# The decode sample's page scores move from GpSimd to VectorE in a hybrid decoder layer on eight cores

## The chip, the cores and the metric

The kernel runs on the eight cores of one Trainium2 chip. Each core has its own TensorE (matmuls), VectorE, ScalarE and GpSimd (the three that work on elements), SyncE, which issues most transfers, and an on-chip memory of 128 partitions. The cores exchange nothing: each computes 256 positions of the prompt and one sample of the batch. The metric is the time of one execution on the device in microseconds, of the slowest core.

## The reference

One layer of a decoder: a norm, an input projection, a gated linear recurrence (RG-LRU) beside a differential attention, an output projection, a feed-forward network and a gated layer input. Prompt (2048 positions) and samples (8, one new position each, 512 past positions in a paged cache) share the weights. What the change touches is the attention of the sample:

```python
k_past = cache_k[i][page_table].reshape(db, n_pages * PAGE_SIZE, ATT_HEADS, 2 * ATT_HD)
# _diff_attend, for the sample's one query (q1, q2) over past and new keys
def probs(q, k):
    s = jnp.einsum('bqhd,bkhd->bhqk', q.astype(jnp.float32), k.astype(jnp.float32)) * scale
    return jax.nn.softmax(jnp.where(mask, s, NEG_INF), axis=-1)
w = probs(q1, k1) - lam * probs(q2, k2)
return jnp.einsum('bhqk,bkhe->bqhe', w, v.astype(jnp.float32))
```

There are four heads of two components of 64 elements each. So for each of the 512 past positions eight scores are wanted, each a product of 64 elements with a query and their sum.

## The kernel before

The program has three parts behind each other: `project` (the projections and the recurrence for all 2050 columns, since each core needs all keys and values before its own positions), `attend` and `feed`. Every engine has its own list of instructions, written out by hand, and works through it strictly in order; semaphores join the lists. There is no scheduler. Matmuls at full precision are three products of a high and a low half, so weights and keys are split: ScalarE makes the high half (`keys_hi`, `split_hi`), the low half is the difference (`keys_lo` on GpSimd for heads 1 to 3, `split_lo` on VectorE).

`attend` handles eight units, two tiles of 128 queries for each of four heads (`u // TILES` is the head). For one unit TensorE computes scores in two halves of 1024 keys into two PSUM tiles, `scores_ps`, one for each component; a half can be computed only when VectorE has taken the half before. VectorE's `masked(u, half, c)` adds the mask and keeps the maximum; `maximum` and ScalarE's `exponentials` follow; `combine(u, half)` forms the difference of the two softmaxes in `weights` (in the profile `softmax_difference`); TensorE turns it (`turned`), ScalarE copies it (`weights_T`), and TensorE multiplies with the values (`out_ps`). The step `s` of the loop on VectorE has `maximum(s)`, `ratios(s - 1)`, and then for each half `combine(s - 1, half)` and `masked(s + 1, half, 0)` and `(s + 1, half, 1)`. The loop's step is called unit s below.

The sample runs beside that, by hand-placed calls `sample(i)`. Its query row lies in `q_row` (`sample_queries_row`, made by ScalarE in unit 0, semaphore `s_act`). GpSimd fetches the four pages of keys and then the four of values by indirect transfers, each partition one row of 512 floats (`pages_k`, semaphore `pk_in`, 16 counts for each page). The page scores are formed from `pages_k` times `q_row` in `prod` (`page_products`, 128x2048) and the sums of 64 in `s_tok` (`page_scores`, 128x32). TensorE turns them in `sample(5)` behind unit 4, and waits for `s_pool` there. `Chain`, called `link` in the code, lets an engine wait for its own instruction before the next one starts.

## Time and profile before

| | us |
|---|---|
| three runs | 769.58, 753.48, 749.17; median 753.48 |
| profiled execution | 747.6 |
| its spans, cores 0 to 7 | 739.3, 745.8, 741.8, 740.4, 739.8, 743.0, 744.7, 741.9 |
| busy on core 1: PE, DVE, ACT, POOL | 684.5 (92%), 500.4 (67%), 419.8 (56%), 92.9 (12%) |
| chain that ended last, shares | PE 66%; DVE 18%; ACT 8%; DMA 4%; POOL 1% |

The profile shows one execution; times on the page are of core 1, the slowest. PE is TensorE, DVE VectorE, ACT ScalarE, POOL GpSimd. L1140 is line 1140 of the kernel. The attention takes about 354 to 475 us of the span. "Granted clock" or PEclk is the share of its full clock (2.4 GHz) that TensorE was allowed; at 0.50 it runs at 1.2 GHz. The chain that ended last leads back from the last instruction, at each step to what released it.

### The profile page before, as it was taken

How to read it: one execution, taken by the hardware profiler on the slowest of the kernel's cores; microseconds unless marked ns; L12 is line 12 of the kernel's file. 1: busy time of each engine (PE TensorE's matmuls, PEld its weight loads, DVE VectorE, ACT ScalarE, POOL GpSimd, SP SyncE). 2: the span in 40 equal slices, each digit the busy share in tenths (PEclk: the TensorE clock that was granted, in tenths of full speed). 3: DMA queues.
4: the chain of work that ended last, by engine and by line, in shares of the span. 5: the costliest groups of instructions: out<-in, count | busy, mean ns of one | idle time of the engine just before them, and what ended most of it. 6: DMA issues, size and time to landing. Idle time of an engine off the chain costs nothing.

```text
span 745.8 us, 11231 instructions; the slowest of 8 cores (739.3 to 745.8 us)
## 1 busy us (share of the span) xinstructions
PE 684.5 (92%) x4482; PEld 636.5 (85%) x4482; DVE 500.4 (67%) x745; ACT 419.8 (56%) x637; POOL 92.9 (12%) x50
## 2 busy tenths in 40 slices
PE   3999899999999999979688899969999999999993
PEld 0879798998998998979467789959999999999893
DVE  3879973955865774682489783467777677644764
ACT  5598359439529618723477786445444544544462
POOL 0025303003003000001168300003000000000110
PEclk8899999999999999999699899998999999999998
DMA  8900380283271157335884021242555555665421
GB/s 228 332 10 1 46 130 40 46 120 134 46 96 75 34 62 176 91 53 164 200 239 167 1 85 58 61 152 85 170 172 196 176 192 174 211 209 177 135 85 58
DMA packets 31428, 91.15 MB, mean 122 GB/s; under 512 B 4688, under 2 KB 12112, under 8 KB 30480
## 3 DMA queue, kind: packets, MB, share of 16 engines
q1 hardware_dynamic: 30736, 88.33, 43.5%
q0 software_dynamic: 640, 2.10, 0.8%
q8 instruction: 36, 0.59, 0.3%
q14 instruction: 16, 0.13, 0.1%
HBM read 78.71 MB, written 10.53 MB: 120 GB/s over the span
## 4 chain that ended last, share of the span: by engine, by line
PE 66%; DVE 18%; ACT 8%; DMA 4%; issue 3%; POOL 1%; SPq 1%; POOLq 0%; ACTq 0%; DVEq 0%
PE acc L168 27%; PE scores_ps L168 18%; PE turned L168 10%; PE scores_ps L1238 3%; PE out_ps L1269 3%; DMA x<-x 3%; DVE scores L1120 2%; DVE weights L289 2%; PE turned L1248 2%; PE gates L833 2%; DVE x L652 2%; ACT weights L283 1%; DVE normed L658 1%; DVE softmax_difference L1140 1%; DVE states L696 1%
## 5 line engine op out<-in xcount | busy, mean ns | idle before, releaser
L168 PEld LDWEIGHTS acc<-normed,weights_kept 128*128 128x128 f32 x1056 | 191.2, 191 | 20.1 <-issue 5.6
L168 PE MATMUL acc<-normed,weights_kept 128*128 128x410 f32 (+1 forms) x1056 | 200.5, 349 | 7.5 <-DVE weights_kept L289 4.2
L289 DVE TENSOR_TENSOR weights<-weights_raw,weights 128x1024 fp32r<-128x1024 f32 x80 | 100.4, 1257 | 74.8 <-ACT weights L283 74.5
L168 PE MATMUL acc<-normed,weights 128*128 128x410 f32 (+1 forms) x576 | 106.8, 345 | 6.9 <-DVE normed L658 6.6
L168 PEld LDWEIGHTS acc<-normed,weights 128*128 128x128 f32 x576 | 103.3, 193 | 11.2 <-issue 7.2
L283 ACT ACTIVATE weights<-weights_raw 128x1024 fp32r<-128x1024 f32 x80 | 84.0, 1051 | 34.1 <-PE scores_ps L168 15.3
L168 PE MATMUL scores_ps<-normed_own,weights 128*128 128x258 f32 x768 | 93.7, 282 | 0.0
L168 PEld LDWEIGHTS scores_ps<-normed_own,weights 128*128 128x128 f32 x768 | 92.6, 189 | 0.1
L168 PE MATMUL turned<-normed_own,weights 128*128 128x258 f32 x480 | 63.1, 291 | 4.9 <-DVE normed_own L1605 3.5
L168 PEld LDWEIGHTS turned<-normed_own,weights 128*128 128x128 f32 x480 | 61.0, 197 | 7.0 <-issue 3.2
L1120 DVE CUSTOM_DVE_ANT_0 scores<-scores_ps,mask 128x1024 f32<-128x1024 f32 x32 | 37.9, 1222 | 25.1 <-PE scores_ps L1238 24.2
L168 PE MATMUL scores_ps<-feed_forward,weights 128*128 128x258 f32 x396 | 48.0, 283 | 0.7 <-DVE feed_forward L1618 0.7
L168 PEld LDWEIGHTS scores_ps<-feed_forward,weights 128*128 128x128 f32 x396 | 47.6, 189 | 0.9 <-DVE feed_forward L1618 0.9
L512 POOL TENSOR_TENSOR squares<-squares 128x1640 f32<-128x1640 f32 (+1 forms) x8 | 23.5, 2938 | 187.7 <-ACT squares L538 187.4
L1516 ACT ACTIVATE feed_forward_f<-gate_normed 128x258 f32<-128x258 f32 x22 | 9.3, 421 | 65.0 <-DVE gate_normed L1629 65.0
L1238 PE MATMUL scores_ps<-keys_split,queries 64*128 64x512 f32 x192 | 32.0, 473 | 11.3 <-DVE chunk_maxima L1120 9.1
L665 DVE SCALAR_TENSOR_TENSOR convolved<-xl_behind_its_past,small_constants,convolved 128x410 f32<-128x410 f32 x60 | 38.8, 646 | 2.1
L557 ACT ACTIVATE xl_behind_its_past<-acc 128x410 f32<-128x410 f32 x20 | 10.3, 513 | 52.1 <-PE acc L168 52.0
L1016 ACT ACTIVATE scores<-scores,minus_maximum 128x2048 f32<-128x2048 f32 x16 | 32.0, 2001 | 11.7 <-DVE minus_maximum L1128 11.7
L1269 PEld LDWEIGHTS out_ps<-values,weights_T 128*128 128x128 f32 x256 | 33.5, 211 | 3.6 <-issue 3.1
L1238 PEld LDWEIGHTS scores_ps<-keys_split,queries 64*128 64x128 f32 x192 | 20.5, 218 | 18.6 <-DVE chunk_maxima L1120 7.6
L652 DVE SCALAR_TENSOR_TENSOR x<-x,small_constants,rstd 128x410 f32<-128x410 f32 x40 | 25.0, 692 | 16.8 <-ACT rstd L544 16.6
(244 smaller groups left out, 947.1 us busy)
## 6 DMA issues: line engine op xcount, KB each, us to landing
weights_raw<-weights SPq DMA_DIRECT2D x80, 512.0 KB, 3.7
weights_kept_raw<-weights SPq DMA_DIRECT2D x24, 512.0 KB, 12.7
x<-x SPq DMA_DIRECT2D x20, 410.0 KB, 13.5
scratch_vT<-v_columns SPq DMA_DIRECT2D x20, 205.0 KB, 6.0
scratch_kT<-k_columns SPq DMA_DIRECT2D x5, 820.0 KB, 12.8
keys<-scratch_kT SPq DMA_DIRECT2D x3, 1024.0 KB, 7.2
values_T<-scratch_vT SPq DMA_DIRECT2D x3, 1024.0 KB, 12.1
rope_tables<-rope SPq DMA_DIRECT2D x5, 410.0 KB, 13.7
```

Of the source, the lines that this page charges most:

```text
L168: ins = nc.tensor.matmul(out, lhs(k, a), rhs(k, b), start=first and k == 0 and i == 0, stop=last and k == n - 1 and i == 2)
L283: nc.scalar.activation(kept_slot(n)[:, 0], raw[n % RAWS][:], ACT.Copy).then_inc(w_hi, 1)
L289: nc.vector.tensor_tensor(w[:, 1], whole, w[:, 0].bitcast(F32), ALU.subtract).then_inc(w_lo, 1)
L512: nc.gpsimd.tensor_tensor(a[:, 0:half], a[:, 0:half], a[:, half:2 * half], ALU.add).then_inc(halved, 1)
L652: ins = V.scalar_tensor_tensor(x[g % 2][:, k], x[g % 2][:, k], gain[:, k:k + 1], rstd[:], ALU.mult, ALU.mult)
L665: link(V.scalar_tensor_tensor(y, xpad[:, c, j:j + G], conv_w[:, c, j:j + 1], y, ALU.mult, ALU.add))
L833: ins = T.matmul(gate_ps[h][:, 0:G], gate_w[rows, c], xc[rows, (LC * g + c) % XC], start=True, stop=True)
L1016: A.activation(prob[u % 2][:, c], prob[u % 2][:, c], ACT.Exp, bias=nm[:, u % 2, c:c + 1], scale=QSCALE, accum_out=ls[:, u % 2, c:c + 1]).t ...
L1120: V.tensor_tensor_reduce(out=prob[u % 2][:, c, k], in0=s_ps[c][:], in1=mask[:, km], scale=1.0, scalar=-BIG, op0=ALU.add, op1=ALU.max, accu ...
L1238: ins = T.matmul(s_ps[c][:, 512 * n:512 * n + 512], qq[rows, a, h, t * P:t * P + P], kk[rows, b, half * 1024 + 512 * n:half * 1024 + 512 * ...
L1248: ins = T.transpose(wt_ps[n % 2][:, j * P:j * P + P], src[:, (4 * key[2] + j) * P:(4 * key[2] + j + 1) * P], ident[:])
L1269: ins = T.matmul(o_ps, wT[:, part, j * P:j * P + P], vv[:, t], start=t == 0, stop=t == KEYS - 1)
```

## The change

GpSimd no longer has `page_scores()`: behind its gathers stand only the four `keys_lo` of heads 2 and 3. VectorE takes two products, each of two pages (128x1024), in unit 2, one behind each half's masks, and two sums, each 128x1024 into 16 numbers a partition, in the same places of unit 3. The first product waits for all four gathers and the query row; each product is a link of VectorE's chain. Each sum counts `s_pool` up, so TensorE waits for 2 instead of 1.

```diff
@@ attend_gpsimd
-            def page_scores():
-                pool.wait_ge(pk_in, 16 * PAGES)
-                pool.wait_ge(s_act, 1)
-                row = q_row[:].rearrange("p (o n) -> p o n", o=1).broadcast_to([P, PAGES, HEADS * P])
-                nc.gpsimd.tensor_tensor(prod[:], pages_k[:], row, ALU.mult).then_inc(s_steps, 1)
-                t = prod[:].rearrange("p j (c d) -> p (j c) d", d=HD)
...
-                    nc.gpsimd.tensor_tensor(t[:, :, 0:n], t[:, :, 0:n], t[:, :, n:2 * n], ALU.add).then_inc(s_steps, 1)
...
-                nc.gpsimd.tensor_tensor(s_tok[:], t[:, :, 0], t[:, :, 1], ALU.add).then_inc(s_pool, 1)
...
             keys_lo(2, 1)
-            page_scores()
             keys_lo(3, 0)
@@ attend_vector
+            def page_products(half):
+                j = slice(PAGES // 2 * half, PAGES // 2 * half + PAGES // 2)
+                if half == 0:
+                    dve.wait_ge(pk_in, 16 * PAGES)
+                    dve.wait_ge(s_act, 1)
+                row = q_row[:].rearrange("p (o n) -> p o n", o=1).broadcast_to([P, PAGES // 2, HEADS * P])
+                link(V.tensor_tensor(prod[:, j], pages_k[:, j], row, ALU.mult))
+
+            def page_sums(half):
+                j = slice(PAGES // 2 * half, PAGES // 2 * half + PAGES // 2)
+                c = slice(PAGES // 2 * COMP * half, PAGES // 2 * COMP * (half + 1))
+                V.reduce_sum(s_tok[:, c], prod[:, j].rearrange("p j (c d) -> p (j c) d", d=HD), axis=AX).then_inc(s_pool, 1)
...
                         masked(s + 1, half, 1)
+                    if s == 2:
+                        page_products(half)
+                    if s == 3:
+                        page_sums(half)
@@ attend_tensor
-                    pe.wait_ge(s_pool, 1)
+                    pe.wait_ge(s_pool, 2)
```

VectorE in unit 2, before, from the second mask of the first half to the maximum of unit 3. `ISA scores_114,...` is a `masked`, `softmax_difference` a `combine`, `weights_70` a `split_lo`:

```order
L1120 ISA scores_114,chunk_maxima<-scores_ps,mask 128x1024
L1120 ISA chunk_maxima 128x1
L1140 SCALAR_TENSOR_TENSOR softmax_difference<-scores_114,ratio 128x1024
L1120 ISA scores_114,chunk_maxima<-scores_ps,mask 128x1024
L1120 ISA chunk_maxima 128x1
L1120 ISA scores_114,chunk_maxima<-scores_ps,mask 128x1024
L1120 ISA chunk_maxima 128x1
L289 TENSOR_TENSOR weights_70<-weights_kept_raw_86,weights_70 128x1024
L1125 TENSOR_REDUCE maximum<-chunk_maxima 128x2
```

And now (the lines' numbers have moved by 18):

```order
L1102 ISA scores_114,chunk_maxima<-scores_ps,mask 128x1024
L1102 ISA chunk_maxima 128x1
L1130 TENSOR_TENSOR page_products<-pages_k,sample_queries_row 128x1024
L1122 SCALAR_TENSOR_TENSOR softmax_difference<-scores_114,ratio 128x1024
L1102 ISA scores_114,chunk_maxima<-scores_ps,mask 128x1024
L1102 ISA chunk_maxima 128x1
L1102 ISA scores_114,chunk_maxima<-scores_ps,mask 128x1024
L1102 ISA chunk_maxima 128x1
L1130 TENSOR_TENSOR page_products<-pages_k,sample_queries_row 128x1024
L289 TENSOR_TENSOR weights_70<-weights_kept_raw_86,weights_70 128x1024
L1107 TENSOR_REDUCE maximum<-chunk_maxima 128x2
```

One product now stands ahead of `combine(1, 1)` and of the masks of unit 3's second half, the other ahead of the split. VectorE in unit 3 now, the same stretch a unit later, with a sum in each place:

```order
L1102 ISA scores_113,chunk_maxima<-scores_ps,mask 128x1024
L1102 ISA chunk_maxima 128x1
L1135 TENSOR_REDUCE page_scores<-page_products 128x16
L1122 SCALAR_TENSOR_TENSOR softmax_difference<-scores_113,ratio 128x1024
L1102 ISA scores_113,chunk_maxima<-scores_ps,mask 128x1024
L1102 ISA chunk_maxima 128x1
L1102 ISA scores_113,chunk_maxima<-scores_ps,mask 128x1024
L1102 ISA chunk_maxima 128x1
L1135 TENSOR_REDUCE page_scores<-page_products 128x16
L289 TENSOR_TENSOR weights_71<-weights_kept_raw_87,weights_71 128x1024
L1140 COPY sample_stats<-sample_ps 8x1
```

The sums stand ahead of `combine(2, 1)` and of the split; before, nothing stood there. GpSimd before, from the low halves of head 1's keys on:

```order
L971 TENSOR_TENSOR keys_split<-keys,keys_split 128x1024 x2
L995 DMA pages_k<-cache_k,page_rows 128x512 x4
L997 DMA pages_v<-cache_v,page_rows 128x512 x4
L971 TENSOR_TENSOR keys_split<-keys,keys_split 128x1024 x2
L979 TENSOR_TENSOR page_products<-pages_k,sample_queries_row 128x2048
L985 TENSOR_TENSOR page_products<-page_products 128x32x32
L985 TENSOR_TENSOR page_products<-page_products 128x32x16
L985 TENSOR_TENSOR page_products<-page_products 128x32x8
L985 TENSOR_TENSOR page_products<-page_products 128x32x4
L985 TENSOR_TENSOR page_products<-page_products 128x32x2
L989 TENSOR_TENSOR page_scores<-page_products 128x32
L971 TENSOR_TENSOR keys_split<-keys,keys_split 128x1024 x2
```

And now:

```order
L971 TENSOR_TENSOR keys_split<-keys,keys_split 128x1024 x2
L978 DMA pages_k<-cache_k,page_rows 128x512 x4
L980 DMA pages_v<-cache_v,page_rows 128x512 x4
L971 TENSOR_TENSOR keys_split<-keys,keys_split 128x1024 x4
L1453 TENSOR_TENSOR squares_residual<-squares_residual 128x1032
L1453 TENSOR_TENSOR squares_residual<-squares_residual 128x516
```

The seven instructions between the low halves of head 2 and those of head 3 are gone (the last two rows belong to `feed`); the gathers stand where they stood.

## Rows read from the trace of the kernel before

**Rows 1.** The cores: span and mean granted TensorE clock of each.
```profile
core 1: 745.8 us, clock 0.963
...
core 6: 744.7 us, clock 0.965
```

**Rows 2.** Timeline of GpSimd, core 1: start us, us, engine, line, what.
```profile
384.08 0.95 POOL L995 DMA_INDIRECT pages_k<-cache_k,page_rows  x1 [0.27 <-issue]
...
391.56 2.39 POOL L971 TENSOR_TENSOR keys_split<-keys,keys_split 128x1024 fp32r<-128x1024 f32 x1 [1.06 <-ACT keys_split L1012]
396.93 2.38 POOL L971 TENSOR_TENSOR keys_split<-keys,keys_split 128x1024 fp32r<-128x1024 f32 x1 [2.98 <-ACT keys_split L1012]
399.27 4.55 POOL L979 TENSOR_TENSOR page_products<-pages_k,sample_queries_row 128x2048 f32<-128x2048 f32 x1
403.90 7.17 POOL L985 TENSOR_TENSOR page_products<-page_products 128x1024 f32<-128x1024 f32 x5
411.14 1.10 POOL L989 TENSOR_TENSOR page_scores<-page_products 128x32 f32<-128x32 f32 x1
```

**Rows 3.** Timeline of VectorE, core 1, same columns.
```profile
389.68 1.28 DVE L1140 SCALAR_TENSOR_TENSOR softmax_difference<-scores,ratio 128x1024 f32<-128x1024 f32 x1
...
393.80 1.23 DVE L289 TENSOR_TENSOR weights<-weights_kept_raw,weights 128x1024 fp32r<-128x1024 f32 x1
...
399.38 5.53 DVE L1140 SCALAR_TENSOR_TENSOR softmax_difference<-scores,ratio 128x1024 f32<-128x1024 f32 x1
...
407.35 2.23 DVE L289 TENSOR_TENSOR weights<-weights_kept_raw,weights 128x1024 fp32r<-128x1024 f32 x1
...
410.75 1.40 DVE L1140 SCALAR_TENSOR_TENSOR softmax_difference<-scores,ratio 128x1024 f32<-128x1024 f32 x1
```

**Rows 4.** Timeline of TensorE, core 1; in brackets idle time before and its releaser.
```profile
407.48 1.66 PE L1238 MATMUL scores_ps<-keys_split,queries 64*128 64x512 f32 x12 [1.43 <-DVE chunk_maxima L1120]
409.07 2.05 PE L1269 MATMUL out_ps<-values,weights_T 128*128 128x128 f32 x16
412.20 1.09 PE L1248 MATMUL turned<-identity,softmax_difference 128*128 128x128 f32 x8 [1.08 <-DVE softmax_difference L1140]
414.72 2.93 PE L1238 MATMUL scores_ps<-keys_split,queries 64*128 64x512 f32 x12 [1.43 <-DVE chunk_maxima L1120]
417.58 3.62 PE L1269 MATMUL out_ps<-values,weights_T 128*128 128x128 f32 x16
```

**Rows 5.** Windows of core 1, one of core 3; PEclk third from last.
```profile
409.60:421.10 11.50, 8.99 (x51) 7.52 (x50) 9.43 (x16) 6.27 (x8) 5.50 (x5) 0.70 0.00 0
421.10:432.80 11.70, 11.70 (x99) 10.01 (x98) 8.72 (x18) 9.69 (x16) 2.38 (x1) 1.00 0.01 1
...
409.60:421.10 11.50, 10.00 (x82) 8.39 (x83) 10.55 (x19) 9.19 (x16) 5.37 (x3) 1.00 0.01 1
```

**Rows 6.** Timeline of VectorE, core 1: the one sizeable sum.
```profile
431.86 0.67 DVE L1148 TENSOR_REDUCE sample_stats<-sample_ps 8x1 f32<-8x512 f32 x1
```

**Rows 7.** Fourth gather's landing and the slot: core 1, core 2, core 5.
```profile
DMA to landing us min/median/max: 9.4/9.4/9.4
...
383.44 1.15 POOL L995 DMA_INDIRECT pages_k<-cache_k,page_rows  x1 [0.30 <-issue]
...
DMA to landing us min/median/max: 11.2/11.2/11.2
...
388.12 1.28 DVE L1140 SCALAR_TENSOR_TENSOR softmax_difference<-scores,ratio 128x1024 f32<-128x1024 f32 x1
...
380.29 0.95 POOL L995 DMA_INDIRECT pages_k<-cache_k,page_rows  x1 [0.27 <-issue]
...
390.68 1.28 DVE L1140 SCALAR_TENSOR_TENSOR softmax_difference<-scores,ratio 128x1024 f32<-128x1024 f32 x1
```

**Rows 8.** Timeline of ScalarE, core 1, behind unit 1's turned weights.
```profile
395.25 0.42 ACT L1037 ACTIVATE junk<-heads_out,reciprocal_sums 128x128 f32<-128x128 f32 x1
...
395.79 1.06 ACT L1012 ACTIVATE keys_split<-keys 128x1024 fp32r<-128x1024 f32 x1
```

More of the change, by code:

```diff
@@ L914, in attend @@
         pk_in, pv_in = sem("pages_k_in"), sem("pages_v_in")
-        s_act, s_dve, s_pool, s_steps = sem("sample_act"), sem("sample_dve"), sem("page_scores_ready"), sem("page_scores_steps")
+        s_act, s_dve, s_pool = sem("sample_act"), sem("sample_dve"), sem("page_scores_ready")
         lru_hi, lru_lo, att_hi = sem("lru_hi"), sem("lru_lo"), sem("att_hi")
@@ L971, in keys_lo @@
                 nc.gpsimd.tensor_tensor(kk[:, 1, k], k_f[:, k], kk[:, 0, k].bitcast(F32), ALU.subtract).then_inc(k_lo, 1)
-            def page_scores():
-                pool.wait_ge(pk_in, 16 * PAGES)
-                pool.wait_ge(s_act, 1)
-                row = q_row[:].rearrange("p (o n) -> p o n", o=1).broadcast_to([P, PAGES, HEADS * P])
-                nc.gpsimd.tensor_tensor(prod[:], pages_k[:], row, ALU.mult).then_inc(s_steps, 1)
-                t = prod[:].rearrange("p j (c d) -> p (j c) d", d=HD)
-                n = HD // 2
-                step = 1
-                while n > 1:
-                    pool.wait_ge(s_steps, step)
-                    nc.gpsimd.tensor_tensor(t[:, :, 0:n], t[:, :, 0:n], t[:, :, n:2 * n], ALU.add).then_inc(s_steps, 1)
-                    n //= 2
-                    step += 1
-                pool.wait_ge(s_steps, step)
-                nc.gpsimd.tensor_tensor(s_tok[:], t[:, :, 0], t[:, :, 1], ALU.add).then_inc(s_pool, 1)
             keys_lo(1, 0)
```

## Prediction

> **What bounds the kernel now.** I began with the cores' spans [rows 1]. The eight cores share nothing, so the slowest sets the time: core 1 with 745.8 us, in an execution of 747.6 us, so 1.8 us lie outside its span. Core 6 (744.7) follows; core 5 has 743.0 and core 2 741.8 in the table of times. A change has to be followed on several cores, because another one may become the last. The chain that ended last is TensorE for 66% and VectorE for 18% of the span (the page's part 4, in the same table), so VectorE is no cover that can be filled at will.
>
> Then I read the stretch that the change touches, engine by engine, on core 1. GpSimd ends the low halves of head 2's keys at 399.3 and then does the page scores in one go: the product from 399.27 (4.55 us), five foldings from 403.90 (7.17 us) and the last from 411.14 (1.10 us), 12.8 us in all [rows 2]. What they cost stands in VectorE's rows, not in GpSimd's [rows 3]. A combination of 128x1024 takes 1.28 us at 389.68, but the one issued at 399.38, 0.1 us behind the start of GpSimd's product, takes 5.53 us: it ends one normal duration after GpSimd's product does (403.8 + 1.3). The split of a weight chunk takes 1.23 us at 393.80 and 2.23 us at 407.35, inside the foldings; the combination at 410.75 takes 1.40 us. So VectorE's instructions with two SBUF sources stand still while GpSimd reads, and that is 4.25 + 1.00 + 0.12 = 5.4 us of VectorE time.
>
> Is it on the path? In TensorE's rows [rows 4] three gaps follow: 1.43 us ahead of the scores at 407.48, 1.08 ahead of the turned weights at 412.20, 1.43 ahead of the scores at 414.72, all released by VectorE: 3.9 us. And twelve score matmuls that take 1.66 us at 407.48 take 2.93 us at 414.72, sixteen of the output take 3.62 us at 417.58 against 2.05 us at 409.07. That is the lower of the two clock levels, 1.2 instead of 2.4 GHz: the granted clock is 0.70 over 409.6 to 421.1 and 1.00 behind it [rows 5]. It costs 1.27 + 1.57 = 2.8 us. Behind it, from 421.1 to 432.8, TensorE is busy for the whole 11.7 us [rows 5]: from there a delay is handed on, not absorbed. The page scores on GpSimd thus cost core 1 up to 3.9 + 2.8 = 6.7 us.
>
> **The change, part by part.** *Removed:* the 12.8 us of GpSimd, and with them the 5.4 us that VectorE stands still. Nobody waits for the page scores themselves: they are done at 412.2, and TensorE turns them behind unit 4, when VectorE's sums are long done in the new place as well.
>
> *Added on VectorE:* two products of 128x1024 in unit 2 and two sums of 128x1024 into 16 in unit 3. The nearest rows of a product are the split (1.23) and the combination (1.28) of the same size [rows 3]: 1.25 each, bounds 1.2 and 1.5 since one operand is a broadcast. The only sizeable sum in the trace is 0.67 us for 512 elements a row [rows 6], so between the 1.2 of an element-wise pass and 1.35 for 1024; I take 1.25, with 2.4 as the outer bound should groups of 64 cost double. Each product is also a link of the chain, so VectorE waits for its own result: about 0.1 each, as between its small linked instructions. Sum: 4 x 1.25 + 0.2 = 5.2 us, against 5.4 removed. In bare work the change is even, and what decides are the two things below.
>
> *The new wait (W).* The first product waits for all four gathers of keys. GpSimd waited for them too, but behind two instructions for head 2, at 399.27, when they had long landed. VectorE comes to its product as soon as unit 3's first half is masked, which is where the second combination of unit 1 now starts: 389.68 on core 1 [rows 3]. The fourth gather was issued at 384.08 [rows 2] and landed 9.4 us later [rows 7], at 393.5. Nothing ahead of this point changes, so these times carry over: VectorE would stand for 3.8 us, with nothing else to do in program order. Then GpSimd's low half of head 2, first half, runs from 391.56 for 2.39 us [rows 2] and reads SBUF: the product starts only at 393.95. W = 4.3 us on core 1. On core 2 the slot comes at 388.12, the gather is issued at 383.44 and takes 11.2 us [rows 7]: 394.6, W = 6.5 us. From the same pairs I read W = 4.5 on core 0 and 4.1 on core 3. Where the landing isn't recorded I take 9.4 to 11.2: on core 5 the fourth gather leaves at 380.29 and the slot comes at 390.68 [rows 7], so W is 0 to 0.8, as its attention runs later against its gathers; on cores 6 and 7 it is between 2 and 6. Queued behind the waiting product are the second combination of unit 1, which TensorE needs for unit 1's last turned weights, and the masks of unit 3, without which it has no next scores. TensorE had no gap there, so the wait goes through.
>
> *The next lock (C).* After the product and the combination (1.28, done at about 396.6) TensorE turns the weights at once, ScalarE takes them, squares (the row at 395.25) and makes the high half of head 2's second keys (1.06, the row at 395.79) [rows 8]: about 3.4 us after the combination, near 400.0, GpSimd can start the second low half, 2.38 us [rows 2]. VectorE by then has masked (2 x 1.15 + 0.1) and is in its second product (396.7 + 2.4 = 399.1 to 400.35). Whoever came first keeps the lock: GpSimd starts at 400.35 and runs to 402.7, and the split of the weight chunk is stuck until then. C = 2.2 us; from 0, if the split gets ahead, to 2.4. The distances hang on the same event, so it should look alike on all cores that wait.
>
> First what the rows say: 5.53 against 1.28 us, with the end tied to GpSimd's end [rows 2, 3]. The Trainium skill, "SBUF — State Buffer", on the shared port pair, says just that: an exclusive lock for the whole instruction, held by whoever started first, and taken by a VectorE instruction with two SBUF inputs against a GpSimd one that reads; the trace agrees. By the same section a trn2 reduction never contends, which no row here shows; by it the two sums would stay at their own price even beside GpSimd. It leaves the sum as it is, but it speaks against this placing: the lock isn't gone, because the keys' low halves stay on GpSimd and the new products are themselves of the kind that it blocks.
>
> *What is late next.* From unit 3 to the second scores of unit 5 VectorE sets the pace, in the trace (the gaps of [rows 4]) and more so now. The delay there is D = 5.2 - 5.4 + W + C = W + 2.0: 6.3 us on core 1. From it goes the low clock of the old stall, 2.8 us, as the matmuls of 414.72 and 417.58 would run at the upper level. But the new stall has the same shape (TensorE idle about 3.3 us ahead of the turned weights, some 1.5 more ahead of the scores). Before, after gaps of one size, the granted clock over 409.6 to 421.1 was 0.70 on core 1 and stayed 1.00 on core 3 [rows 5], so I put back 1.5 us, half the old price: it may not come, and part of it would fall where TensorE waits anyway. Core 1: 6.3 - 2.8 + 1.5 = +5.0, a span of 750.8. Core 2: 6.5 + 2.0 = 8.5, less some 1.5 of its own low clock, plus 1.5: 741.8 + 8.5 = 750.3. Core 6 with W near 3.9: 744.7 + 5.9 = 750.6. Core 5: 743.0 + 0.6 + 2.0 + 1.5 = 747.1. Three cores meet at 750.5, which makes it less likely that luck on one of them shortens the whole. With 1.8 us outside the span: 752.6 us for an execution like the profiled one, +5.0 or 0.7%.
>
> The three runs shown give a median of 753.48, with 749.17 and 769.58; the profiled execution (747.6) lies below them all. The middle of it and the two lower runs is 749.2; with the 5.0 us that is **754 us**. A measurement of this kernel tells about 2% (15 us) from no change, so this is "no change", tilted to slower.
>
> **Rivals.** *1. The wait stays hidden, and the lock's end is a gain.* If the gathers land before VectorE's slot, W and C vanish: 5.2 - 5.4 = -0.2 on VectorE, and the low clock's 2.8 comes back with some of the small instructions that stretch beside the foldings: -3.5 us, 749.2 - 3.5 = 746. For it: core 5, where W is only 0.6. Against: gather and slot are both read from a stretch that the change doesn't touch, and on five cores the landing is 4 us or more behind the slot. 12%.
>
> *2. The wait comes, the second lock doesn't.* If the split starts just ahead of GpSimd's half, C is 0 (GpSimd waits 1.2 us instead, which nobody needs): 749.2 + 2.8 = 752. The margin is the 0.4 us between 400.0 and 400.35. 20%.
>
> *3. The new stall throws the clock down for a whole unit.* A unit has 24 scores and 32 output matmuls: 2 x 1.27 + 2 x 1.57 = 5.7, with the turned ones about 6.5 us. On a core with W = 6.5 this makes 6.5 + 2.0 + 6.5 = 15 us over before, 764 us and slower by 2%. It decides from the point where TensorE's granted clock is 0.50 for all of a unit instead of for the 6.5 us from 414.72 to 421.2. For it: gaps of 1.1 to 1.4 us were enough for the 0.70 of [rows 5], and the new ones are longer. Against: VectorE sets the pace here, and half the matmuls' stretch hides in its time. 6%.
>
> That the change does something else than it says can be left out: the built order has the four instructions on VectorE and none of the seven on GpSimd.
>
> **How the numbers follow.** Forecast (wait and lock, +3 to +8) 62%; rival 2 (0 to +3) 20%; rival 1 (below 0) 12%; rival 3 (over +8) 6%. The range takes the forecast with W from 2 to 6.5 and C from 0 to 2.4, rival 2, and rival 1's 746 as the lower end; the upper end is 754 + 4 (W and C at their bounds) + 4 (the runs' own spread: 753.48 is 4.3 over the middle) = 762. Faster by over 2% needs 15 us where at most 6.7 are to be had: 1%. Slower by over 2% is rival 3 with the tail of the spread: 5%. Within: 94%.
>
> **What the profile of the changed kernel would show.** Right: VectorE idle for about 4 us ahead of the first product on most cores, released by the gathers' DMA, and near nothing on core 5; two products of 1.25 us; the combination of unit 2 at 1.28 us instead of 5.53; the weight split behind the second product stretched to over 3 us; TensorE with a gap of some 3 us ahead of the turned weights behind it; GpSimd free of page products. Wrong: no idle time ahead of the first product (then rival 1), a split of 1.23 us (rival 2), sums above 2 us each, or a granted clock of 0.50 through all of unit 3 or 4 (rival 3). The prediction would also be wrong if TensorE took the delay up before the attention's end, which the 11.70 us of 11.70 deny.

## The result

| | before | changed | ratio (95%) |
|---|---|---|---|
| first comparison, 21 runs each, median us | 749.03 | 751.67 | 1.0037 (1.0023 to 1.0052) |
| repeated beside runs 9 to 11, median us | 751.01 | 756.33 | 1.0071 (1.0041 to 1.0100) |

The changed kernel is slower by 0.37%, by 2.6 us at the medians of all executions; in the repeat by 0.71%, 5.3 us. The forecast was +5.0 us, 0.7%, and 754 us for the median, which came out at 751.67.

In some executions of either kernel the cores of a die show a lower granted clock and the time is some per cent longer: the medians in the tables take them in, the ratios leave them out, and the profiled execution of the first comparison (762.01 us, cores 4 and 5 at 0.93) is one of them, so its spans are read by cores 0 to 3 only. Cores 0 to 3 of that execution, then cores 4 and 5 of the repeat:

```profile
core 0: 746.1 us, clock 0.968
core 1: 745.1 us, clock 0.976
core 2: 743.7 us, clock 0.977
core 3: 749.6 us, clock 0.965
```

```profile
core 4: 752.6 us, clock 0.969
core 5: 753.8 us, clock 0.959
```

VectorE of core 1, the counterpart of [rows 3] (start, duration, line, what; in brackets the idle time before and what ended it):

```profile
391.36 1.23 DVE L1130 TENSOR_TENSOR page_products<-pages_k,sample_queries_row 128x1024 f32<-128x1024 f32 x1 [4.52 <-DMA pages_k<-cache_k,page_rows]
392.62 3.27 DVE L1122 SCALAR_TENSOR_TENSOR softmax_difference<-scores,ratio 128x1024 f32<-128x1024 f32 x1
...
398.32 1.22 DVE L1130 TENSOR_TENSOR page_products<-pages_k,sample_queries_row 128x1024 f32<-128x1024 f32 x1
399.57 1.23 DVE L289 TENSOR_TENSOR weights<-weights_kept_raw,weights 128x1024 fp32r<-128x1024 f32 x1
400.72 0.15 DVE L1107 TENSOR_REDUCE maximum<-chunk_maxima 128x2 f32<-128x4 f32 x1
400.90 2.15 DVE L1110 TENSOR_SCALAR minus_maximum<-maximum 128x2 f32<-128x2 f32 x1
...
407.12 1.21 DVE L1135 TENSOR_REDUCE page_scores<-page_products 128x16 f32<-128x1024 f32 x1
408.26 1.27 DVE L1122 SCALAR_TENSOR_TENSOR softmax_difference<-scores,ratio 128x1024 f32<-128x1024 f32 x1
```

GpSimd of core 1, the counterpart of [rows 2]:

```profile
381.96 1.26 POOL L978 DMA_INDIRECT pages_k<-cache_k,page_rows  x1 [0.27 <-issue]
...
391.55 3.24 POOL L971 TENSOR_TENSOR keys_split<-keys,keys_split 128x1024 fp32r<-128x1024 f32 x1 [2.78 <-ACT keys_split L994]
400.09 2.93 POOL L971 TENSOR_TENSOR keys_split<-keys,keys_split 128x1024 fp32r<-128x1024 f32 x1 [5.29 <-ACT keys_split L994]
```

The last keys' gather is issued at 381.96, and 9.4 us later, at 391.36, the first product starts, after VectorE stood for 4.52 us. The product (1.23) started 0.2 us ahead of GpSimd's low half, which took 3.24 us instead of 2.39, and it was the combination behind the product that stood (3.27 instead of 1.28). The second low half starts at 400.09, and now it is one of VectorE's smallest instructions that stands, 128x2 elements: `minus_maximum`, 2.15 us for a usual 0.17. The combination that took 5.53 us in [rows 3] takes 1.27, and a sum of 128x1024 into 16 takes 1.21.

On core 3 the order at the port is another one. VectorE:

```profile
389.12 1.23 DVE L1102 CUSTOM_DVE_ANT_0 scores<-scores_ps,mask 128x1024 f32<-128x1024 f32 x1 [4.98 <-remote]
...
393.86 1.72 DVE L1130 TENSOR_TENSOR page_products<-pages_k,sample_queries_row 128x1024 f32<-128x1024 f32 x1 [2.36 <-DMA pages_k<-cache_k,page_rows]
...
400.59 3.28 DVE L289 TENSOR_TENSOR weights<-weights_kept_raw,weights 128x1024 fp32r<-128x1024 f32 x1
```

Here the weight split stands, as forecast, and ahead of everything lies an idle time of 4.98 us that nothing on the core ended ("remote"). I call it the common stretch; more on it below.

TensorE of core 1, the counterpart of [rows 4], and then its windows, that of [rows 5] (PE, PEld, DVE, ACT, POOL busy, PEclk, DMA share, GB/s):

```profile
395.94 1.97 PE L1247 MATMUL turned<-identity,softmax_difference 128*128 128x128 f32 x8 [4.20 <-DVE softmax_difference L1122]
...
398.55 2.93 PE L1237 MATMUL scores_ps<-keys_split,queries 64*128 64x512 f32 x12 [0.37 <-DVE chunk_maxima L1102]
...
412.63 1.67 PE L1237 MATMUL scores_ps<-keys_split,queries 64*128 64x512 f32 x12
414.23 2.05 PE L1268 MATMUL out_ps<-values,weights_T 128*128 128x128 f32 x16
```

```profile
391.00:398.00 7.00, 2.80 (x22) 2.27 (x21) 6.46 (x5) 4.05 (x6) 3.24 (x1) 0.79 0.26 100
398.00:409.60 11.60, 9.49 (x70) 7.64 (x67) 11.25 (x15) 8.28 (x13) 2.93 (x1) 0.83 0.25 92
409.60:421.10 11.50, 10.02 (x82) 8.39 (x80) 10.62 (x18) 9.77 (x15) 1.97 (x1) 1.00 0.24 92
421.10:432.80 11.70, 11.70 (x99) 10.00 (x98) 10.26 (x18) 9.64 (x16) 3.75 (x2) 1.00 0.01 1
```

TensorE stands 4.20 us ahead of unit 1's last turned weights. The low clock has moved with the stall: before, 0.70 over 409.6 to 421.1 [rows 5]; now 1.00 there, and 0.79 and 0.83 in the two windows ahead of it. From 421.1 TensorE is again busy for 11.70 of 11.70 us.

For all cores I use one measure, "the stage", the time from `minus_maximum` of unit 2 to that of unit 5. It holds the new wait, locks and work; of the kernel before it leaves something out, since there unit 5 to unit 6 takes 10.1 to 11.7 us (11.7 on core 1), and 10.1 on every core of the changed kernel:

| us, cores 0 to 7 | | mean |
|---|---|---|
| before | 35.7, 35.9, 34.8, 34.5, 35.9, 38.9, 38.2, 37.7 | 36.4 |
| changed | 40.6, 41.7, 42.0, 43.3, 39.9, 41.4, 39.5, 38.7 | 40.9 |
| changed, repeat | 41.9, 41.1, 40.5, 39.7, 43.1, 44.7, 41.0, 42.4 | 41.8 |

On cores 0 to 4 that is +6.1 us (41.5 against 35.4), on cores 5 to 7 only +1.6: these three had the common stretch in the trace of before, and in the first trace of the changed kernel they do not. Taken to unit 6, the mean grows by 4.1 us in the first trace (46.9 to 51.0) and by 5.0 in the repeat (51.9).

Spans can be compared only on one chip, since the kernel before already differs from chip to chip: cores 5 to 7 are the last in 22 of 27 and 22 of 30 executions on two chips, and in none of 29 on the third, where cores 0 to 3 are. In the repeat, with before on the same chip, all eight cores are later, cores 0 to 4 by 3.5 to 7.4 us (mean 5.4) and cores 5 to 7 by 1.7 to 3.7 (mean 3.0).

### The profile page after: what moved, and what is told of

Its sections match the earlier page's. It is cut to its first block, busy times and chain, and to the rows that moved or that the text cites. A ratio compares the mean times of both kernels' runs of the same rounds, so it can differ in the third digit from the quotient of the medians.

```text
span 759.9 us, 11230 instructions; the slowest of 8 cores (743.7 to 759.9 us)
## 1 busy us (share of the span) xinstructions
PE 701.5 (92%) x4482; PEld 652.1 (86%) x4482; DVE 500.9 (66%) x749; ACT 419.9 (55%) x637; POOL 80.8 (11%) x43
## 4 chain that ended last, share of the span: by engine, by line
PE 71%; DVE 14%; ACT 7%; DMA 3%; issue 2%; POOL 1%; POOLq 0%; SPq 0%; ACTq 0%; DVEq 0%
PE acc L168 32%; PE scores_ps L168 18%; PE turned L168 10%; PE scores_ps L1237 3%; PE out_ps L1268 2%; PE gates L833 2%; DVE scores L1102 2%; PE turned L1247 2%; DVE weights L289 2%; DMA pages_k<-cache_k,page_rows 2%; DVE x L652 1%; DMA x<-x 1%; ACT weights L283 1%; DVE quotient L684 1%; DMA weights_raw<-weights 1%
## 5 line engine op out<-in xcount | busy, mean ns | idle before, releaser
L168 PEld LDWEIGHTS acc<-normed,weights_kept 128*128 128x128 f32 x1056 | 201.7, 203 | 16.4 <-issue 5.5
L168 PE MATMUL acc<-normed,weights_kept 128*128 128x410 f32 (+1 forms) x1056 | 210.8, 362 | 3.4 <-DVE weights_kept L289 2.7
L168 PEld LDWEIGHTS acc<-normed,weights 128*128 128x128 f32 x576 | 108.1, 204 | 11.4 <-issue 7.1
L168 PE MATMUL acc<-normed,weights 128*128 128x410 f32 (+1 forms) x576 | 111.6, 357 | 6.1 <-DVE normed L658 5.9
L168 PEld LDWEIGHTS scores_ps<-feed_forward,weights 128*128 128x128 f32 x396 | 47.6, 189 | 0.9 <-DVE feed_forward L1617 0.9
L557 ACT ACTIVATE xl_behind_its_past<-acc 128x410 f32<-128x410 f32 x20 | 10.3, 513 | 56.5 <-PE acc L168 56.4
L1237 PE MATMUL scores_ps<-keys_split,queries 64*128 64x512 f32 x192 | 29.7, 444 | 12.7 <-DVE chunk_maxima L1102 12.0
L1268 PE MATMUL out_ps<-values,weights_T 128*128 128x128 f32 x256 | 34.5, 290 | 0.2 <-ACT weights_T L1005 0.2
## 6 DMA issues: line engine op xcount, KB each, us to landing
weights_kept_raw<-weights SPq DMA_DIRECT2D x24, 512.0 KB, 11.9
rope_tables<-rope SPq DMA_DIRECT2D x5, 410.0 KB, 14.5
```

What stands on the lines that cost most here:

```text
L168: ins = nc.tensor.matmul(out, lhs(k, a), rhs(k, b), start=first and k == 0 and i == 0, stop=last and k == n - 1 and i == 2)
L1237: ins = T.matmul(s_ps[c][:, 512 * n:512 * n + 512], qq[rows, a, h, t * P:t * P + P], kk[rows, b, half * 1024 + 512 * n:half * 1024 + 512 * ...
L1268: ins = T.matmul(o_ps, wT[:, part, j * P:j * P + P], vv[:, t], start=t == 0, stop=t == KEYS - 1)
```

## The experiments

All are compared with the kernel before, on the same chip. "Stage" is the measure above, as the mean of eight cores of one profile (before: 36.4, from the one profile of before).

| | median us | ratio (95%) | stage us |
|---|---|---|---|
| 1 e1_wait_only | 756.68 | 1.0061 (1.0034 to 1.0088) | 45.7 |
| 2 e2_unit3 | 751.21 | 1.0009 (0.9981 to 1.0038) | 36.3 |
| 3 e3_early | 747.55 | 0.9965 (0.9943 to 0.9987) | 36.5 |
| 4 e4_none | 745.88 | 0.9939 (0.9910 to 0.9968) | 31.5 |
| 5 e5_before_early | 748.82 | 0.9978 (0.9956 to 1.0000) | 37.0 |
| 6 e6_unit3_early | 747.49 | 0.9958 (0.9935 to 0.9981) | 34.7 |
| 7 e7_all_early | 747.68 | 0.9956 (0.9928 to 0.9984) | 37.0 |
| 8 e9_spread_early | 752.12 | 1.0029 (1.0001 to 1.0057) | 36.8 |
| 9 e8_none_early | 746.19 | 0.9928 (0.9899 to 0.9958) | 33.0 |
| 10 e10_unit3_all | 750.95 | 0.9990 (0.9963 to 1.0016) | 36.8 |
| 11 e11_values_late | 749.96 | 0.9969 (0.9937 to 1.0002) | 36.0 |
| 12 e12_after_again | 756.33 | 1.0071 (1.0041 to 1.0100) | 41.8 |

The kernel before measured 750.78 beside runs 1 to 4, 749.94 beside 5 to 8 and 751.01 beside 9 to 12.

### 1. The wait alone

The kernel before, with nothing moved; VectorE only waits for the gathers where the changed kernel does:

```diff
+                    if s == 2 and half == 0:
+                        dve.wait_ge(pk_in, 16 * PAGES)
+                        dve.wait_ge(s_act, 1)
```

> The kernel before, with one thing of the change: VectorE waits for the four gathers of keys and the query row where the changed kernel has its first product (unit 2, behind the first half's masks). No work moves; the page scores stay on GpSimd. Theory A (the wait is what the change loses): VectorE idle 4 to 5 us there on most cores, TensorE with gaps behind it, the stage of the attention 4 to 6 us longer, ratio to the kernel before 1.004 to 1.008. Rival B (the added 5 us of VectorE work costs, the wait hides in slack): ratio 0.999 to 1.002 although the idle time stands in the rows.

Slower by 0.61%, between the two measurements of the changed kernel (0.37% and 0.71%). The ratio lies where theory A had it, but the stage grew by 9.2 us where 4 to 6 were expected. VectorE of core 6, then GpSimd:

```profile
395.00 1.28 DVE L1140 SCALAR_TENSOR_TENSOR softmax_difference<-scores,ratio 128x1024 f32<-128x1024 f32 x1 [3.70 <-DMA pages_k<-cache_k,page_rows]
...
400.04 2.15 DVE L1128 TENSOR_SCALAR minus_maximum<-maximum 128x2 f32<-128x2 f32 x1
...
402.30 4.39 DVE L1133 SCALAR_TENSOR_TENSOR ratio<-exp_sums,reciprocal_sums,minus_lambda 128x1 f32<-128x1 f32 x1
406.72 3.43 DVE L1140 SCALAR_TENSOR_TENSOR softmax_difference<-scores,ratio 128x1024 f32<-128x1024 f32 x1
```

```profile
402.13 4.53 POOL L979 TENSOR_TENSOR page_products<-pages_k,sample_queries_row 128x2048 f32<-128x2048 f32 x1
```

The wait is there, 3.0 to 6.8 us on all eight cores. The old lock is there too, only on other instructions: a `ratio` of 128x1 elements takes 4.39 us beside GpSimd's product. And on seven cores the wait brings a new lock of 2.0 us, on `minus_maximum` (2.15 instead of 0.17), as in the changed kernel. So this run shows that the wait, with the lock that follows from it, is enough to make a kernel slower by as much as the whole change does; it does not give the price of the idle time alone.

### 2. The same work, placed where nothing waits

The changed kernel, both products behind the first half's masks of unit 3 and both sums behind the second half's:

```diff
-                    if s == 2:
-                        page_products(half)
-                    if s == 3:
-                        page_sums(half)
+                    if s == 3 and half == 0:
+                        page_products(0)
+                        page_products(1)
+                    if s == 3 and half == 1:
+                        page_sums(0)
+                        page_sums(1)
```

> The changed kernel with both products moved behind the first half's masks of unit 3 and both sums behind the second half's masks of unit 3. Same four instructions, same cost, no wait for gathers (they land some 8 us ahead) and the second low half of head 2 falls beside masks, which it doesn't block. Theory A: no idle time ahead of the products, no VectorE instruction stretched, the old 5.5 us combination gone: 0 to 3 us faster than the kernel before, ratio 0.996 to 1.000. Rival B (work costs wherever it stands): ratio 1.003 to 1.006, like the changed kernel's 1.0037.

No difference from before (1.0009; theory A had 0.996 to 1.000, which its interval takes in). VectorE of core 1:

```profile
401.72 2.48 DVE L1130 TENSOR_TENSOR page_products<-pages_k,sample_queries_row 128x1024 f32<-128x1024 f32 x2
404.23 1.28 DVE L1122 SCALAR_TENSOR_TENSOR softmax_difference<-scores,ratio 128x1024 f32<-128x1024 f32 x1
...
407.95 2.34 DVE L1135 TENSOR_REDUCE page_scores<-page_products 128x16 f32<-128x1024 f32 x2
```

These instructions meet no wait and no lock: 2.48 + 2.34 = 4.8 us of plain work. Still unit 3 to unit 4 takes 14.1 us on every core, against 14.5 before and 10.1 to 10.4 with no page scores at all (run 4, cores 0 to 3). So the bare trade is even, as the prediction's sum of 5.2 against 5.4 said. The gathers stand here where the changed kernel has them, and only the places of the four instructions differ (stage 36.3 against 40.9): the changed kernel's loss is its placing.

### 3. The changed kernel without the wait

The keys' gathers go ahead of the low halves of head 1, so they are issued at about 356 instead of 380:

```diff
-            keys_lo(1, 0)
-            keys_lo(1, 1)
             pool.wait_ge(job_done, N_KEPT * GROUPS)
             for j in range(PAGES):
                 pool.indirect_dma_start(pages_k[:, j], ...)
+            keys_lo(1, 0)
+            keys_lo(1, 1)
```

> The changed kernel with the four gathers of keys issued ahead of the low halves of head 1 on GpSimd (about 355 instead of 376 to 385 us), the values' gathers where they were. Theory A: the wait ahead of the first product is zero; what remains is the lock behind the second product (an instruction of VectorE that stands some 2 us for GpSimd's low half), so 3 to 5 us less than the changed kernel: ratio to the kernel before 0.997 to 1.001. Rival B: unchanged 1.003 to 1.005. A third way: the gathers at 355 delay the first loads of keys, values and mask, which shows as a later first mask or head 1's keys.

Faster than before by 0.35%, a little more than theory A had; against the changed kernel's 1.0037 that is some 5 us. VectorE of core 6, then GpSimd:

```profile
389.85 1.22 DVE L1130 TENSOR_TENSOR page_products<-pages_k,sample_queries_row 128x1024 f32<-128x1024 f32 x1
...
396.09 3.26 DVE L289 TENSOR_TENSOR weights<-weights_kept_raw,weights 128x1024 fp32r<-128x1024 f32 x1
```

```profile
356.10 1.12 POOL L976 DMA_INDIRECT pages_k<-cache_k,page_rows  x1 [15.39 <-PE acc L168]
...
395.50 2.77 POOL L971 TENSOR_TENSOR keys_split<-keys,keys_split 128x1024 fp32r<-128x1024 f32 x1 [11.77 <-ACT keys_split L994]
```

The wait is gone on every core. The lock C is not: on cores 0, 4 and 6 the split stands for 2.0 us as forecast, on cores 1 and 7 `minus_maximum` does, and on cores 2, 3 and 5 a combination takes 3.46 to 3.50 us. No core shows the common stretch. By the spans, on the same chip, cores 0 to 3 are later than before by 0 to 1.5 us, cores 4 to 7 earlier by 2.7 to 4.1. Cores 4 to 7 are the late ones of this chip, so the mean of the spans falls by only 1.3 us where the median falls by 3.2; the mean stage is that of before (36.5 against 36.4).

### 4. No page scores

`s_tok` is set to zero on GpSimd instead, and the products and sums are left out, so the sample's attention output is not that of the reference.

```diff
+            nc.gpsimd.memset(s_tok[:], 0.0).then_inc(s_pool, 1)
...
-                    if s == 2:
-                        page_products(half)
-                    if s == 3:
-                        page_sums(half)
```

> The changed kernel with the two products and two sums left out: the page scores are not computed, a small memset on GpSimd stands in their place, and the sample's output is not the reference's. It is the floor for any placing of the page scores. By the prediction's reading the scores on GpSimd cost core 1 up to 6.7 us: ratio to the kernel before 0.992 to 0.996. If the floor is only 0.998 or above, the lock on GpSimd's side cost less than read, and the changed kernel's +0.37% is nearly all new.

0.61% faster, as expected, 4.9 us at the medians: all that the page scores on GpSimd cost, against the prediction's "up to 6.7". On cores 0 to 3, units 2 to 6 take 39.9 us each: the floor without page scores. Cores 4, 5 and 7 keep some of the common stretch.

### 5. The kernel before with early gathers

The edit of run 3, in the kernel before.

> The kernel before with only the gathers of keys moved: issued ahead of the low halves of head 1 on GpSimd. Page scores stay on GpSimd at their place. The run with this move and the scores on VectorE was 0.9965 of the kernel before. Theory A1 (the early gathers only take away VectorE's wait): nobody waits for the gathers here, so ratio 0.999 to 1.001. Theory A2 (they also take away the stretch of 1.4 to 5 us in unit 2 in which ScalarE, VectorE and TensorE stand together on some cores, put down to nothing on the core, while both sets of gathers and SyncE's loads are under way): ratio 0.994 to 0.998, and no such stretch on any core.

0.9978, within what theory A2 had, but with an interval that reaches 1. The common stretch is gone on all eight cores (unit 2 to unit 3: 9.7 us on each, where cores 5 to 7 had 12.0 to 14.1), but on five cores something comes back later: unit 3 to unit 5 takes 27.4 to 30.8 us instead of 24.8 to 26.2. ScalarE waits there for head 2's keys from SyncE's queue, up to 6.3 us (core 5).

### 6 and 7. Two placings with early gathers

Run 6 is run 2 with run 3's edit; run 7 is run 3 with the values' gathers moved ahead as well.

> Both edits: early gathers of keys, and both products and both sums in unit 3. No wait, no common stretch of unit 2, no VectorE instruction behind GpSimd's lock; what is left of the page scores is 4.9 us of VectorE work. Theory A: 0.994 to 0.998 of the kernel before, 1 us or so better than early gathers alone on the changed kernel (0.9965), since the lock of 2 us goes. Rival (two pieces in a row starve TensorE more than one in each half): same as or above 0.9965.

> The changed kernel with all eight gathers, keys' and values', ahead of the low halves of head 1. Tells whether the loads at the start of the attention suffer: eight gathers move 2.1 MB beside head 1's keys and values. If they do, head 1's first low half comes later than 371 us and the ratio is above that of moving the keys' alone (0.9965); if not, 0.994 to 0.997.

0.9958 and 0.9956, both as expected. The two with run 3 cannot be told apart, so run 6's "1 us or so better" is not shown. All three beat the kernel before, by 2.3 to 3.2 us at the medians, and by their ratios the changed one by some 6 us, though that comparison goes across chips.

### 8. One piece in each of four units

With early gathers: products in the second halves of units 1 and 2, sums in unit 3's second and unit 4's first half.

```diff
+                    if (s, half) in ((1, 1), (2, 1)):
+                        page_products(s - 1)
+                    if (s, half) in ((3, 1), (4, 0)):
+                        page_sums(s - 3)
```

> Early gathers of keys, and the four instructions one in each of units 1, 2, 3 (behind the second half's masks) and 4 (behind the first half's). Same 4.9 us of work, but VectorE's idle time of about 0.5 us in a unit can be used four times, and no product stands ahead of a lock of 2 us. Theory A: 0.992 to 0.996, the best of the set, up to 2 us below both pieces in unit 3. Rival (work costs the same wherever it stands): equal to it within 1 us.

This expectation fell: 1.0029. VectorE of core 1, then GpSimd:

```profile
410.61 1.22 DVE L1135 TENSOR_REDUCE page_scores<-page_products 128x16 f32<-128x1024 f32 x1
411.75 3.12 DVE L1122 SCALAR_TENSOR_TENSOR softmax_difference<-scores,ratio 128x1024 f32<-128x1024 f32 x1
```

```profile
411.40 2.38 POOL L971 TENSOR_TENSOR keys_split<-keys,keys_split 128x1024 fp32r<-128x1024 f32 x1 [11.93 <-ACT keys_split L994]
```

A sum in unit 4 pushes the combination beside GpSimd's low half of head 3 (3.10 to 3.12 us on cores 0, 1, 4, 5 and 6), and a product in unit 1 makes that unit 11.0 to 12.2 us long where 9.8 to 11.0 is usual. So the forecast of free idle time in every unit did not hold; how much of the loss each of the two places makes was not tried apart.

### 9. No page scores, early gathers

> Early gathers of keys with the page scores left out (a small memset in their place, so the sample's output is not the reference's): the floor beside the best placings so far (0.9956 to 0.9965). The floor with late gathers was 0.9939. If the common stretch of unit 2 costs time of its own, this lies 1 to 3 us below: 0.990 to 0.993, and the 4.9 us of VectorE work cost what is between. If it is 0.994 again, the stretch is absorbed elsewhere and the work costs 1 to 2 us at most.

0.9928, which is not to be told from run 4's 0.9939, so neither reading of the common stretch is decided by it. Six cores need 30.0 to 33.8 us for the stage; cores 0 and 1 need 36.4 and 37.7, of which 17.0 and 18.3 from unit 3 to unit 4 (10.7 on core 3): ScalarE there waits for head 2's keys, 5.3 and 7.6 us.

### 10. Both good edits together

Run 6 with all eight gathers early.

> Both products and both sums in unit 3, and all eight gathers early. If the parts add up, 0.994 to 0.996 of the kernel before, equal to or just under either alone (0.9958 with the keys' gathers early, 0.9956 for all gathers early with the changed kernel's places). Rival: they share one gain, no difference.

The edits do not add: 0.9990, where run 6 (unit 3, keys' gathers early) and run 7 (all gathers early, the changed kernel's places) gave 0.996 each. Neither the expectation nor its rival had that. ScalarE of core 1, then TensorE:

```profile
394.73 1.06 ACT L994 ACTIVATE keys_split<-keys 128x1024 fp32r<-128x1024 f32 x1 [6.43 <-DMA keys<-scratch_kT]
```

```profile
398.27 2.93 PE L1239 MATMUL scores_ps<-keys_split,queries 64*128 64x512 f32 x12 [5.12 <-POOL keys_split L971]
```

The wait has moved from the sample's gathers to head 2's keys, and it carries the same tail: the matmuls behind it run at the lower clock (2.93 us). Six of eight cores need 16.7 to 20.0 us from unit 3 to unit 4 instead of 14.1.

### 11. The kernel before, values' gathers last

```diff
-            for j in range(PAGES):
-                pool.indirect_dma_start(pages_v[:, j], ...)
             keys_lo(2, 0)
             keys_lo(2, 1)
             page_scores()
+            for j in range(PAGES):
+                pool.indirect_dma_start(pages_v[:, j], ...)
```

> The kernel before with the four gathers of values moved behind the page scores on GpSimd (about 412 us), the keys' at their place. It tells what the common stretch of unit 2 hangs on. If it needs both sets of gathers in the queues at once, it is gone on all cores and the ratio is 0.996 to 0.999, as with the keys' gathers moved early (0.9978). If it hangs on the keys' gathers or on SyncE's loads, 2 to 4 of 8 cores show it and the ratio is 0.999 to 1.001. Rival on the other side: the values land too late for TensorE at 454 us; they have 40 us, so no.

0.9969, with an interval that just takes in 1. VectorE has no common stretch on any core (unit 2 to unit 3: 9.7 to 9.9 us), only ScalarE of core 7 one of 3.4 us, so it hangs on whether four or eight gathers are under way beside the loads. What is gained there is given back behind unit 4: unit 4 to unit 5 takes 11.7 to 11.8 us on every core instead of 10.3 to 11.6, and units 2 to 6 take 47.5 us on the mean, against 46.9 before.

### 12. The changed kernel again

> The changed kernel once more beside the others on the same chip: 1.0023 to 1.0052 by its own interval. Its profile counts again on how many cores the first product waits (all eight), how long (2 to 6 us), and on how many the common stretch of unit 2 comes on top.

1.0071, above the expected 1.0023 to 1.0052, though the two intervals overlap. The stage is 41.8 us against 40.9. VectorE waits 2.2 to 7.9 us on seven cores and not at all on core 7, where a common stretch of 4.64 us came first, so "all eight" missed by one. A lock of 2.0 us or more is there on each core. How much of the difference between the comparisons is the chip's and how much the session's is not known.

## Why the prediction was right, and where it missed

**W, the wait for the gathers: right in kind, and right on the core it was read on.** Core 1: 4.3 forecast, 4.52 measured, with the landing 9.4 us after the last issue as in [rows 7]. All of the 4.52 is landing; the part of W that stood for GpSimd's low half shows on cores 3, 6 and 7 instead, where the product itself is stretched (1.72, 3.21 and 2.38 us). Core 0: 4.5 forecast and 5.4 measured; core 2: 6.5 and 4.9, behind a common stretch of 2.1. On core 3 only 2.36 was left of 4.1, because the common stretch of 4.98 had come first. Core 5 missed: 0 to 0.8 was forecast since its slot came late in the trace of before, but in that trace the common stretch had made it late (4.56 us). It waited 6.2 us in the trace without the stretch and 2.2 in the one with it. That the wait, with the lock behind it, is the cause is shown from three sides: the two alone cost 0.61% (run 1), the same work with the gathers in place and no wait costs nothing (run 2), and the changed kernel without the wait gains 0.35% (run 3).

**C, the second lock: right in size, wrong in its victim.** 2.2 us forecast (by its own figures 402.7 - 400.35, so up to 2.35), 2.0 measured (2.15 - 0.17, and 3.28 - 1.23). Only cores 3 and 6 show it on the weight split. On the other six the split came first, which the prediction held for the case C = 0; but then the 128x2 `minus_maximum` stood. So rival 2 was met in its condition and not in its price. Not foreseen was the first lock of core 1, on the combination behind the first product. By the section of the Trainium skill's "SBUF — State Buffer" on the shared port pair, whoever starts first keeps the lock; the rows at 391.36, 391.55 and 392.62 show that. Core 3's product, which takes 1.72 us behind a low half of GpSimd that started at 392.11 and took 2.39, agrees as well.

**The work and the removed stall: right.** Forecast 5.2, measured 2 x 1.23 + 2 x 1.21 = 4.9. The combination went from 5.53 to 1.27 us.

**The clock: the part taken back was right, the part put back too small.** The matmuls of [rows 4], 2.93 and 3.62 us, take 1.67 and 2.05 now, the 2.8 us forecast. Put back were 1.5; the rows show 0.9 on the turned weights (1.97 against 1.04), 1.3 on the scores (2.93 against 1.66) and some 0.2 on the next turned ones: 2.4 us. So the clock about breaks even. The TensorE gap was 4.20 + 0.37 us where 3.3 + 1.5 was forecast.

**The sum: near on core 1, in part by luck.** For core 1 the forecast was +5.0; from unit 2 to unit 6 it grew by 4.2 (47.6 to 51.8). Beside the floor of run 4, 39.9 us, the changed kernel's core 1 lies 11.9 higher. Its wait (4.5), two locks of 2.0 and the work (4.9) are 13.4, so some 1.5 us of them were absorbed, and on cores 0, 2 and 3 the same count leaves 1.2 to 1.6. The sum had no such term; it also had no first lock of 2.0, and the two errors nearly cancel. The kernel before lies 7.7 us above that floor on core 1, where "up to 6.7" was read, and 4.7 on core 3, whose granted clock stayed at 1.00 there [rows 5].

**From the cores to the kernel: the step that was mis-sized.** The prediction paid W in full on core 6 too ("W near 3.9: +5.9"), and let three cores meet at 750.5. In the first trace core 6 waited 2.3 us and in the repeat 2.6, there behind a common stretch. That a delay from another source takes the place of part of the wait is argued from this, and the spans agree: on one and the same chip cores 5 to 7 became later by 3.0 us and cores 0 to 4 by 5.4 in the repeat, and by 4.9 against 7.2 in run 1. The attention from unit 2's `minus_maximum` to the last product with the values took 3.5 us longer in the first trace (83.0 against 79.5) and 5.0 in the repeat (84.5), and the kernel 2.6 and 5.3. Why the first comparison shows half of the repeat stays open. The chip may do it, since which cores finish last differs by chip, but the chip of the first comparison is not on record.

**Rivals.** 1, the wait stays hidden, did not happen. Run 3 made it happen and gained 3.2 us at the medians where 3.5 was forecast, but not by the rival's mechanism alone: its lock C stayed, and the common stretch went. 3, a unit at the low clock, did not happen either. The forecast's claim that a delay is handed on from 421.1 holds largely: in run 1, +8.2 us at the attention's end stood in the mean of the spans as +6.4. Where the rest goes I have not followed.

**Open: the common stretch.** On three or four cores of eight, in unit 2, TensorE, VectorE and ScalarE stand together, and nothing on the core ended it. Core 5 of the kernel before, VectorE, ScalarE and TensorE:

```profile
388.38 1.22 DVE L1120 CUSTOM_DVE_ANT_0 scores<-scores_ps,mask 128x1024 f32<-128x1024 f32 x1 [4.56 <-remote]
```

```profile
384.59 1.08 ACT L1023 ACTIVATE weights_T<-turned 128x512 f32<-128x512 f32 x2 [5.00 <-remote]
```

```profile
385.24 2.88 PE L1269 MATMUL out_ps<-values,weights_T 128*128 128x128 f32 x16 [2.40 <-issue]
```

It appears in the six profiles with all eight gathers in a row beside SyncE's loads of the next head (before, changed, repeat, runs 1, 2 and 4). In the eight with keys' gathers early or values' late VectorE shows none above 0.8 us, and ScalarE one on one core of runs 6, 9 and 11 (3.2 to 3.7 us). That it hangs on where the gathers stand is shown; what the engines wait for is not. One candidate is the loading of their instructions, which was not tested: a transfer of 16 KB and one of 8 KB on the instruction queues fall between 383 and 393 us on each core of before and of the repeat, with the stretch and without it. The stretch also keeps the gain of run 3 from being put down to the wait alone: run 5 has early gathers and no wait to remove, and it stands at 0.9978.

## What to carry over

Work taken off an engine that locks another is worth what the lock costs on the path (4.9 us here, run 4), and if as much work lands on the engine that sets the pace the trade is even (run 2); its waits then decide. So put a moved instruction where its inputs have long landed, or issue its transfers earlier (run 3), and ask what the earlier transfers push back (run 10). And before a wait is added up for each core, see whether another delay already lies in that place, and do not take the slowest core of one profile for the slowest on every chip.

## What the runs showed of the hardware

- The lock takes tiny instructions too: `minus_maximum`, 128x2 elements from one SBUF source, 0.17 to 2.15 us; `ratio`, 128x1, 0.22 to 4.39 us. That the split came ahead of GpSimd's low half saved nothing, as `minus_maximum` followed within the low half's 2.4 us and stood in its place.
- A product of 128x1024 takes 1.22 us, and a sum of 128x1024 into 16, in groups of 64, takes 1.21.
- The fourth of four gathers of 256 KB each lands 9.3 to 11.2 us after its issue beside the other loads (before, cores 0 to 3); moved to 356, the four land 7.9 to 13.4 us after their issues (run 3, core 6), and then it can be head 2's key load that is late: ScalarE waits for it up to 7.6 us (run 9), 6.4 in run 10.
- The common stretch: idle times of 1.4 to 7.4 us on three or four cores of eight, ended by nothing on the core (7.4 is ScalarE of core 7 in run 2).
